# An eleven-buffer opening with rows and sums a block ahead, and k's stacks first, in a two-layer hybrid backbone

## The edit

The early buffers become eight (two as before, three in the memory of tg and the q and o scratch, three behind xo), and the five mid buffers serve in the opening too, so eleven more buffers are there. The splits of the first weight tiles are bound to rows instead of sums. In the item list, rows 0 stand before `spread`, and `modsum`, `modk` and `norm0` of block j+1 stand ahead of `first` k of block j. The squares of xo move from ScalarE to VectorE. k's stacks come before q's, each as two copies over both outer runs instead of two for each, and k's rotation is summed right behind its products; the parts filled in before the first scores go from three to five.

```diff
@@ -68,7 +68,7 @@
 WS = 3
 MORE = 2 * WS
 BANKS = 4
-EARLY = 2
+EARLY = 8
 XCHUNKS = 4
 XK = KT // XCHUNKS
 GROUPS, ROWS = 4, 32
@@ -263,19 +263,17 @@
                     return [("first", kind, j)]
 
                 it += [("square", j) for j in range(KT)]
-                it += [("stat", 0, 0), ("rstd", 0, 0), ("spread",)]
-                it += rows_at(0) + summed(0) + first("k", 0) + rows_at(1) + summed(1)
-                it += first("v", 0) + first("k", 1) + first("v", 1) + first("q", 0) + rows_at(2) + first("q", 1)
-                it += summed(2) + rows_at(3)
-                for j in range(2, KT):
-                    it += first("k", j) + summed(j + 1) + rows_at(j + 2) + first("v", j) + first("q", j)
+                it += [("stat", 0, 0), ("rstd", 0, 0)] + rows_at(0) + [("spread",)]
+                it += summed(0) + rows_at(1)
+                for j in range(KT):
+                    it += summed(j + 1) + first("k", j) + rows_at(j + 2) + first("v", j) + first("q", j)
                 it += [("table",)] + k + v + slots
                 fill(1)
                 modulate()
                 it.append(("vturn", 0))
                 fill(1)
-                it += stacks + [("stack", keys, n) for n in range(3)]
-                fill(3)
+                it += [("stack", keys, n) for n in range(3)] + stacks
+                fill(5)
                 blocks, n_fill = [1, 2, 3, CTX_BLK, CTX_BLK + 1], (2, 1)
             else:
                 wc = [self.tile("wc", 0, j)[0] for j in range(KT)]
@@ -397,10 +395,9 @@
             t.u, splits = splits, splits + 1
 
         self.split_after, self.low_after = {}, {}
-        at = {item[0:1] + (item[1].n,) if item[0] == "modsum" else item: n for n, item in enumerate(self.items)
-              if item[0] in ("modsum", "modk", "norm0")}
-        opening = [(at["modsum", 0], None), (at["modsum", 1], at["modk", 1]), (at["norm0", 1], at["norm0", 1]),
-                   (at["norm0", 5], at["norm0", 5])]
+        at = {("row", item[1].n) if item[0] == "row" else item: n for n, item in enumerate(self.items)
+              if item[0] == "norm0" or item[0] == "row" and item[1].early() and item[2]}
+        opening = [(at["row", j], at["row", j]) for j in range(WS)] + [(at["row", KT - 1], at["norm0", KT - 2])]
         for t in self.split:
             if t.u <= WS:
                 after, low = opening[t.u]
@@ -411,7 +408,7 @@
             self.split_after.setdefault(after, []).append(t)
             t.begins = after
 
-        self.tiles.sort(key=lambda t: t.begins)
+        self.tiles.sort(key=lambda t: (t.begins, t.split))
         for n, t in enumerate(self.tiles):
             t.raw = n
         self.tables_after = max(t.raw for pair in self.pairs if pair.early() for t in pair.tiles)
@@ -422,16 +419,19 @@
         keyed = next(n for n, item in enumerate(self.items)
                      if item[0] == "vturn" and item[1] or item[0] == "stack" and (item[1].kind, item[1].layer) == ("k", 1))
         users = [[] for _ in range(RAW + MORE + EARLY + MID)]
-        free = [-1] * RAW + [last_split[n // 2].ends for n in range(MORE)] + [-1] * EARLY + [attended] * MID
+        free = [-1] * RAW + [last_split[n // 2].ends for n in range(MORE)] + [-1] * EARLY + [-1] * MID
         for t in self.tiles:
             def allowed(slot):
                 if RAW <= slot < RAW + MORE:
                     return last_split[(slot - RAW) // 2].raw < t.raw
                 if slot >= RAW + MORE + EARLY:
-                    return t.begins > attended and t.ends < keyed
-                return slot < RAW or t.raw in early
-
-            t.slot = min(filter(allowed, range(RAW + MORE + EARLY + MID)), key=lambda slot: free[slot])
+                    return t.begins > attended and t.ends < keyed or t.raw in early
+                return slot < RAW or t.raw in early or t.split and t.u < WS
+
+            def freed(slot):
+                return max(free[slot], attended) if slot >= RAW + MORE + EARLY and t.begins > attended else free[slot]
+
+            t.slot = min(filter(allowed, range(RAW + MORE + EARLY + MID)), key=freed)
             free[t.slot] = t.begins if t.split else t.ends
             before = users[t.slot]
             self.raw_before[t.raw] = before[-1] if before else None
@@ -440,6 +440,7 @@
             t.raw_use = len(before)
             before.append(t)
         self.mid_last = [users[n][-1] for n in range(RAW + MORE + EARLY, RAW + MORE + EARLY + MID)]
+        self.mid_first = [users[n][0] for n in range(RAW + MORE + EARLY, RAW + MORE + EARLY + MID)]
 
     def last(self, kind, layer, i=None):
 
@@ -504,15 +505,18 @@
         mid, kS, v_all = z6["mid"], z6["kS"], z6["v_all"]
         z5 = zone([("early", [P, EARLY, KT * P], F32)], [("szb", [P, PAIRS, MIX], F32)])
         early, szb = z5["early"], z5["szb"]
-        tg = sb("tg", [P, 2, MIX])
-        q_raw, q_shuf, q_out = sb("q_raw", [P, MIX]), sb("q_shuf", [P, PAIRS * BLK]), sb("q_out", [P, PAIRS * BLK])
-        o_half, o_sum = sb("o_half", [HD, 2 * BLK]), sb("o_sum", [P, BLK])
+        z7 = zone([("early1", [P, 3, KT * P], F32)],
+                  [("tg", [P, 2, MIX], F32), ("q_raw", [P, MIX], F32), ("q_shuf", [P, PAIRS * BLK], F32),
+                   ("q_out", [P, PAIRS * BLK], F32), ("o_half", [HD, 2 * BLK], F32), ("o_sum", [P, BLK], F32)])
+        early1 = z7["early1"]
+        tg, q_raw, q_shuf, q_out, o_half, o_sum = (z7[n] for n in ("tg", "q_raw", "q_shuf", "q_out", "o_half", "o_sum"))
         z1 = zone([("yS", [P, 2, CT, MIX], F32R)],
                   [("yf", [P, CT, BLK], F32), ("h_own", [P, KT, BLK + 2], F32), ("x_own", [P, KT, BLK], F32),
                    ("hf1", [P, 4, LAT], F32), ("cb1", [P, BLK + 2], F32), ("cu1", [P, BLK + 2], F32),
                    ("cv1", [P, BLK], F32), ("th1", [P, BLK], F32)],
                   [("xs", [P, KT, STORE], F32)])
-        z2 = zone([("xo", [P, KT, OUTER], F32), ("vraw", [P, KEYS], F32), ("k_raw", [P, KEYS], F32),
+        z2 = zone([("xo_", [P, KT, OUTER], F32), ("early2", [P, 3, KT * P], F32)],
+                  [("xo", [P, KT, OUTER], F32), ("vraw", [P, KEYS], F32), ("k_raw", [P, KEYS], F32),
                    ("k_shuf", [P, WIN], F32), ("k_out", [P, WIN], F32)], [("m", [P, KT, MIX], F32)])
         z3 = zone([("hO", [P, 2, KT, OUTER], F32R), ("mask_f", [P, 6, BLK], F32)],
                   [("prob", [P, 2, CTX_BLK * BLK], F32), ("pt", [P, 2, 2 * CTX_BLK * BLK], F32R),
@@ -524,6 +528,7 @@
                    ("th", [P, STORE], F32)])
         yS, xs, yf, h_own, x_own = (z1[n] for n in ("yS", "xs", "yf", "h_own", "x_own"))
         xo, vraw, k_raw, k_shuf, k_out, m = (z2[n] for n in ("xo", "vraw", "k_raw", "k_shuf", "k_out", "m"))
+        early2 = z2["early2"]
         hO, mask_f, prob, pt, q_st, x1 = (z3[n] for n in ("hO", "mask_f", "prob", "pt", "q_st", "x1"))
         acc, sq, hf = (z4[n] for n in ("acc", "sq", "hf"))
         hf1 = z1["hf1"]
@@ -550,6 +555,7 @@
         row_done, rows_kept, mod_done, modv_ready, moda_ready, modg_ready, own_t, own_ready = (
             sem(n) for n in ("row_done", "rows_kept", "mod_done", "modv_ready", "moda_ready", "modg_ready",
                              "own_t", "own_ready"))
+        sqo_ready = sem("sqo_ready")
         sq_ready, sq_used, sq_added, sum_done, rms_ready, rstd_ready, spread_done, acc_ready = (
             sem(n) for n in ("sq_ready", "sq_used", "sq_added", "sum_done", "rms_ready", "rstd_ready",
                              "spread_done", "acc_ready"))
@@ -627,8 +633,8 @@
         def sq_before(layer, j, n):
 
             if layer < 0:
-                return 2 * j + n
-            return 2 * KT + (2 * layer + n) * KT + j
+                return j
+            return KT + (2 * layer + n) * KT + j
 
         def added_before(layer, j, n):
 
@@ -675,7 +681,8 @@
             if t.slot < RAW + MORE:
                 return more[:, t.slot - RAW]
             if t.slot < RAW + MORE + EARLY:
-                return early[:, t.slot - RAW - MORE]
+                e = t.slot - RAW - MORE
+                return early[:, e] if e < 2 else early1[:, e - 2] if e < 5 else early2[:, e - 5]
             return mid[:, t.slot - RAW - MORE - EARLY]
 
         def wait_raw_free(eng, t):
@@ -758,6 +765,19 @@
                 return [(0, WIN, CTX)]
             return [(0, HALF + part.col, part.w)]
 
+        def k_places(part, half, x, g):
+
+            if part.src == "o":
+                at = kS[half:half + HD, x, g, 0:HALF]
+                return bass.AP(at.tensor, at.offset, [list(at.ap[0]), [HALF + MAIN, 2], [1, HALF]])
+            _, b, n = key_cols(None, part)[0]
+            return kS[half:half + HD, x, g, b:b + n]
+
+        def k_source(t, part, g):
+
+            r = roped(t, part)[g * HD:(g + 1) * HD]
+            return r.rearrange("p (a b) -> p a b", a=2) if part.src == "o" else r
+
         def runs(blocks):
 
             out_ = []
@@ -775,10 +795,10 @@
                 before = plan.raw_before[t.raw]
```

(57 more changed lines are left out.)

## The program it belongs to

```python
mod_x = einsum('bd,de->be', silu(c), w_mod[l]) + b_mod[l]     # also for c_ctx
shift_x, scale_x, gate_x = split(mod_x[:, None, :], 3, axis=-1)
hx = rms_norm(x, norm_w[l]) * (1.0 + scale_x) + shift_x
hc = rms_norm(ctx, norm_w[l]) * (1.0 + scale_c) + shift_c
px, pc = project(hx, w_in[l]), project(hc, w_in[l])           # conv, q, k, v, gates
q_x, k_x = rope_2d(px[4]), rope_2d(px[5])
attn_x = latent_attention(q_x, k_x, v_x, k_c, v_c, attn_sink[l])   # softmax over 3 blocks + context
```

## The kernel as it stood

| | |
|---|---|
| device time, median of 3 runs | 732.76 us (731.01 to 733.55) |
| profiled execution: its span on the slowest core | 728.2 us |
| spans of the 8 cores | 725.9 to 728.2 us |
| TensorE busy | 669.8 us (92%) |
| VectorE / ScalarE busy | 388.2 us (53%) / 267.6 us (37%) |
| data moved by the core | 99.12 MB, mean 136 GB/s |
| weight tiles loaded into raw / early / mid / more | 108 / 6 / 29 / 29, 512 KB each |
| x in: xs and xo | 4 x 642 KB and 4 x 254 KB |

### Profiler output for the unedited kernel

One profiled execution on the slowest core, in us unless ns is written; L12 is line 12 of the kernel. 1 busy time (PEld: TensorE's weight loads), 2 busy tenths in 40 slices (PEclk: granted clock), 3 DMA queues, 4 the chain that ended last, 5 costly groups with the idle time before them and its releaser, 6 DMA issues.

```text
span 728.2 us, 15303 instructions; the slowest of 8 cores (725.9 to 728.2 us)
## 1 busy us (share of the span) xinstructions
PE 669.8 (92%) x5336; PEld 642.9 (88%) x5336; DVE 388.2 (53%) x875; ACT 267.6 (37%) x577; POOL 26.3 (4%) x21
## 2 busy tenths in 40 slices
PE   3569979999999999999999999999899698999995
PEld 2468879899999999989999999999799598999995
DVE  0346766657656567646644632435445784564423
ACT  4333653343533443424342422114334453233222
POOL 0000000000000000000000000000016500000000
PEclk9999998999999999999999999999999989999998
DMA  8675311031131311331133595433377256677671
GB/s 245 221 209 198 117 59 59 30 117 59 59 117 59 118 59 59 117 117 59 59 117 116 173 293 203 132 130 117 94 211 205 85 160 186 199 227 207 197 232 30
DMA packets 27770, 99.12 MB, mean 136 GB/s; under 512 B 2992, under 2 KB 4656, under 8 KB 27568
## 3 DMA queue, kind: packets, MB, share of 16 engines
q1 hardware_dynamic: 27552, 95.51, 41.8%
q10 hardware_dynamic: 144, 2.63, 1.2%
HBM read 97.61 MB, written 0.52 MB: 135 GB/s over the span
## 4 chain that ended last, share of the span: by engine, by line
PE 77%; DVE 9%; issue 6%; ACT 4%; DMA 2%; DVEq 1%; SPq 1%; POOL 0%; ACTq 0%; POOLq 0%
PE pp L1500 17%; PE pp L1502 16%; PE pp L1501 16%; PE pp L1510 12%; PE pS L1634 3%; PE pM L1538 2%; PE pS L1620 2%; DMA xo<-xo_in 2%; PE pS L1621 2%; PE pp L1645 1%; PE pp L1646 1%; DVE kS L1102 1%; PE pS L1538 1%; PE pp L1578 1%; DVE hf L1133 1%
## 5 line engine op out<-in xcount | busy, mean ns | idle before, releaser
L1500 PE MATMUL pp<-hS,ws 128*128 128x256 f32 (+2 forms) x768 | 241.8, 315 | 4.1 <-DVE hS L714 2.2
L1502 PE MATMUL pp<-hS,ws 128*128 128x256 f32 (+2 forms) x768 | 238.6, 311 | 0.0
L1501 PE MATMUL pp<-hS,ws 128*128 128x256 f32 (+2 forms) x768 | 238.1, 310 | 0.0
L1500 PEld LDWEIGHTS pp<-hS,ws 128*128 128x128 f32 x768 | 145.6, 190 | 8.2 <-issue 8.1
L1501 PEld LDWEIGHTS pp<-hS,ws 128*128 128x128 f32 x768 | 146.0, 190 | 0.1
L1502 PEld LDWEIGHTS pp<-hS,ws 128*128 128x128 f32 x768 | 145.9, 190 | 0.0
L828 ACT ACTIVATE ws<-raw 128x1024 fp32r<-128x1024 f32 x52 | 54.9, 1056 | 30.9 <-PE pp L1502 30.8
L1121 DVE TENSOR_TENSOR ws<-raw,ws 128x1024 fp32r<-128x1024 f32 x47 | 57.3, 1220 | 10.9 <-ACT ws L828 10.8
L987 ACT ACTIVATE tg<-pp 128x384 f32<-128x384 f32 (+2 forms) x48 | 18.3, 384 | 94.0 <-PE pp L1502 71.4
L1417 DVE TENSOR_TENSOR pt<-pS,pt 128x512 fp32r<-128x512 f32 (+1 forms) x56 | 31.4, 608 | 21.4 <-ACT pt L1044 21.4
L1500 PE MATMUL pp<-yS,ws 128*128 128x384 f32 (+1 forms) x128 | 40.2, 314 | 0.0
(11 more groups left out here) (198 smaller groups left out, 1053.1 us busy)
## 6 DMA issues: line engine op xcount, KB each, us to landing
raw<-wt SPq DMA_DIRECT2D x108, 512.0 KB, 4.6
mid<-wt SPq DMA_DIRECT2D x29, 512.0 KB, 5.0
more<-wt SPq DMA_DIRECT2D x29, 512.0 KB, 5.0
early<-wt SPq DMA_DIRECT2D x6, 512.0 KB, 5.9
xs<-xs_in SPq DMA_DIRECT2D x4, 642.0 KB, 8.6
x<-xs_in ACTq DMA_DIRECT2D x1, 2568.0 KB, 17.1
xo<-xo_in SPq DMA_DIRECT2D x4, 254.0 KB, 10.1
out<-h_own SPq DMA_DIRECT2D x2, 256.0 KB, 2.9
```

The costliest lines, as they stand in the source:

```text
L1500: pe.matmul(o, hi, a[:, 0, k, c], start=first, stop=False)
L1501: pe.matmul(o, hi, a[:, 1, k, c], start=False, stop=False)
L1502: last = pe.matmul(o, lo, a[:, 0, k, c], start=False, stop=end)
```

## On the chip

Faster: a run takes 1.5% less time than it did.

The changed kernel took 721.3 us (median of 5 runs) against 731.18 us for the kernel before (5 runs); the ratio is 0.9852, 95% interval [0.9828, 0.9876], so it is 1.2 to 1.7% faster. The spans of the eight cores were 715.0 to 720.9 us, where before they were 725.9 to 728.2 us.

The account below looks back on a forecast made before the run. TensorE was taken to bound nearly the whole kernel, so only its waits in the opening and before the first scores could pay: 732.8 - 10 - 2, about 721 us, range 715 to 729.

Parts of the forecast that it names:

- Rounds of the norm: Opening: with the sum a block ahead, each round takes 4.6 us instead of 5.35, about 1 us less; six rounds give 6 us.
- Another 4 us ahead of the rounds: Opening, before the six rounds: rows 0 fill a TensorE wait, and the second round waits for no buffer or sum; 4 us.
- the wait for the reciprocal: Opening, before the rounds: TensorE's wait into which rows 0 move, counted within the 4 us.
- Nothing lost behind the rounds: End of the opening: no loss was counted there; the opening's gain was 6 us in rounds and 4 us before them.
- 10 us for the opening: Whole opening: 6 us from six shorter rounds and 4 us from what comes before them.
- The transfers keep up: Opening: some 13.6 MB before its last rows, at 256 GB/s about 53 us, wanted near 60 us.
- The first scores: Before the first scores: k's stacks first and two more parts cover a 5.1 us wait; about 3 us lost later, net 2.
- the softmax of the last steps: End of the first layer's attention: two filler parts are lacking, so about 3 us of softmax latency shows.
- The other side: Opening: seventeen queued tiles instead of six delay x by 4 us, rows starve, kernel near 736 us; chance of slower 0.07.

## Afterwards

### Why the forecast time held, and which step of it failed

The main cause of the gain is the order of the opening. Before, TensorE's small sum of w_mod for the next block stood in its list behind k's product, which waited for the norm; in the new order rows and sum stand a block ahead, and TensorE's own work sets the pace. The opening ends 9.2 us earlier (84.3 to 75.1 us), and the whole kernel is 9.9 us faster. With the old order and all eleven new buffers it ended at 84.7 us and the undisturbed cores took 726.8 us, as before the change (726.9 us); with the new order and the old six buffers it ended at 73.9 us and they took 717.3 us, as with the whole change.

- **Rounds of the norm, 6 us from taking TensorE out of the ring (norm, k's product, next sum): right in mechanism, smaller in size.** The forecast had rounds of 4.6 us. Most are 4.8 us, and the chain shows TensorE itself as their bound, where before they were 5.4 to 6.2 us. The five rounds from the third to the eighth sum became 3.8 us shorter (28.6 to 24.8 us). With the sum put back behind k's product, and all else as changed, the rounds were 5.36 us and the opening lost 4.2 us. The Trainium skill, page "PSUM — Partial Sum Buffer", section "Engine vs sequencer instructions", says that matmuls start and complete in program order; the runs agree, as the small sum waited each time for the product that stood ahead of it, and moving it was worth 4.2 us.
- **Another 4 us ahead of the rounds: more than that, and wrong in part of the reason.** The third sum came 7.9 us earlier (48.2 to 40.3 us), and 5.5 us of this were there with the sum put back behind k's product. The forecast counted rows 0 in the wait for the reciprocal, and the first sum did come 2.7 us earlier (27.7 to 25.0 us). It also counted a buffer that the second round would no longer wait for; but before the change TensorE waited for no tile at all between 18 and 112 us, and the kernel with the old six buffers ended its opening at 73.9 us, no later than with the new ones. The forecast left out that the rows must lie a block ahead: the swap of sum and product alone, in the kernel before, gained 1.7 us, as TensorE then waited 5.9 us (1.6 us before) for ScalarE's copies of the rows.
- **Nothing lost behind the rounds: missed.** From the eighth sum to the end of the opening it took 7.5 us before and 10.0 us after. The low half of a weight tile now stands in the last round, which took 6.2 us, and the forecast had no term for it. The forecast 10 us for the opening came near the measured 9.2 because this loss met a larger gain ahead of the rounds, which is luck.
- **The transfers keep up: nearly right.** In the changed kernel TensorE waited 0.3 to 2.8 us for tiles of w_mod (median of eight cores 1.4), where it waited for none before; with the new order and six buffers it was 0 to 1.7 us (median 0.7). The forecast's rate was low: it took 256 GB/s, the mean of the first 20 us, while the same kernel drew 320 GB/s from 8 to 22 us.
- **The first scores, 5.1 us covered, 3 us given back, net 2 us: this step failed.** The 5.1 us wait did go, but the stretch from the end of the opening to layer 1 took 488.4 us before and 488.5 us after, so the net is nothing. It has three terms. The changed opening with the joined copies of k, the one thing of the second part left in it, had a stretch of 485.6 us, 2.8 us less. k's stacks first, with its rotation summed early, gave 1.9 us more (483.7 us with three parts). The two further parts cost 4.8 us where the forecast said 3, and what they covered by then was a wait of only 1.2 us.
- **Where the two parts were missing.** The forecast named the softmax of the last steps, and 2.3 us are there, at the last product of probabilities and v. It missed that the same two parts shift all later fillers against the sums of w_mod: near 290 us TensorE waited 3.3 us for modv, which VectorE reached only after the low half of a weight and those of the probabilities; before the change and with three parts this wait is 1.6 us. Both waits stand in stretches with a granted clock of 0.83, part of them at 1.2 instead of 2.4 GHz; with three parts the stretches looked at had a clock of 1.00. Of the 4.8 us, 3.9 us are waits (14.4 us between the first scores and layer 1, against 9.3 us and the 1.2 us ahead of the scores with three parts). That the other 0.9 us are the lower clock is not shown.
- **The other side, x landing 4 us later behind seventeen tiles: did not happen.** TensorE's last product of squares started at 21.7 us before and 21.3 us after (medians of eight cores; 22.3 and 23.9 us on core 4, the slowest after). The Trainium skill, page "DMA: Bandwidth & Descriptors", section "Two DMAs through the same engine are not ordered", says that descriptors within one queue of one DMA engine start in order; that agrees with a queue in which the tiles behind x do not hold it up.

The forecast time of 721 us and the measured 721.3 us agree better than the terms do: the forecast took off 12 us and the change took off 9.9. It counted from 732.8 us, and in the five runs that stand beside the changed kernel the one before took 731.18 us. That the two misses cancelled is luck.

What the best of these runs says: the new order with joined copies, k's stacks first and three parts took 711.3 us on undisturbed cores, 6 us less than the changed kernel (another chip; the kernel before took 726.9 us on undisturbed cores of that one).

### What to carry to other kernels

When a round is a ring over several in-order engines, look for the small instruction that stands behind a large waiting one in one engine's list, and move it a round ahead together with what feeds it. Here the new order was worth 9.2 us, moving the sum alone 1.7 us, and eleven more buffers nothing. Fillers are a fixed stock: spending two of them on a wait must be priced at the far end, and after another fix in the same change has shortened that wait (5.1 to 1.2 us here) they may no longer be needed. TensorE's busy share of 98% before (9.78 of 10 us) did not mean that the stretch could not shrink; the spacing of one repeated instruction showed it.

### What the runs showed of the hardware that was not expected

Three rounds before (61.27 to 77.97 us) and three after (50.30 to 64.71 us) hold the same 175 matmul records at a granted clock of 1.00, but TensorE's busy time in them is 15.99 of 16.70 us before and 14.41 of 14.41 us after: 1.6 us of the busy time before was no work. Small waits inside a round hide in it. Here, before the change, the product at 65.80 us started 0.49 us after the one ahead of it, where the next follow 0.12 to 0.19 us apart, and 0.20 us of that counts as a wait:

```profile
65.31 0.28 PE L1580 MATMUL pp<-hS,ws 128*128 128x256 f32 x1
65.80 0.36 PE L1578 MATMUL pp<-hO,ws 128*128 128x254 f32 x1 [0.20 <-DVE hO L1144]
65.99 0.28 PE L1579 MATMUL pp<-hO,ws 128*128 128x254 f32 x1
```

With DMA shares of 1.00, the changed kernel drew 326 to 331 GB/s on a core from 20 to 50 us while all eight did the same. The kernel before drew 194 to 218 GB/s there at shares of 0.60 to 0.64, but from 8 to 22 us a core of it drew 320 GB/s too; the 256 GB/s that the forecast took is the mean of its first 20 us, in which the transfers also had to start.

```profile
8.00:22.00 14.00, 9.13 (x64) 4.88 (x64) 0.00 (x0) 7.90 (x16) 0.00 (x0) 1.00 0.99 320
```
